# The last turn of the expert loop: order of its products and weights, and how its rows enter the combine

**Profiler page.** How to read it: one execution, slowest core, us unless ns; L and a number is a source line. 1 busy time by engine, 2 the same in 40 slices (tenths; PEclk the granted TensorE clock), 3 DMA queues, 4 the chain that set the end, 5 groups by cost and what they waited for, 6 DMA issues and landing times. The chain is left out here.

```text
span 2172.6 us, 34436 instructions
## 1 busy us (share of the span) xinstructions
PE 2092.2 (96%) x14101; PEld 1403.9 (65%) x14101; DVE 861.6 (40%) x1911; ACT 356.6 (16%) x731; POOL 104.0 (5%) x107
## 2 busy tenths in 40 slices
PE   8999999999999999999999999999999998899886
PEld 7888888868888888555555555546557444444443
DVE  3476766224766669534121111131663311111112
ACT  3321112321111130330000000012132000000001
POOL 0000000000000010000010101110000011011000
PEclk9999999999999999999999999999999999999998
DMA  8646668332576675337999999993234899999994
GB/s 302 232 174 247 237 232 290 135 117 101 211 252 251 239 249 186 140 134 297 405 423 426 426 425 424 419 395 128 108 116 175 355 378 423 424 424 426 424 412 182
DMA packets 135480, 616.03 MB, mean 284 GB/s; under 512 B 8692, under 2 KB 15916, under 8 KB 102752
## 3 DMA queue, kind: packets, MB, share of 16 engines
q1 hardware_dynamic: 123184, 584.37, 68.0%
q0 software_dynamic: 10336, 26.36, 3.5%
q10 hardware_dynamic: 1872, 4.08, 0.5%
HBM read 593.97 MB, written 29.88 MB: 287 GB/s over the span
## 5 line engine op out<-in xcount | busy, mean ns | idle before, releaser
L757 PE MATMUL T<-X,ring 128*128 128x256 f32 x1536 | 337.6, 379 | 0.7 <-ACT X L1435 0.7
L757 PEld LDWEIGHTS T<-X,ring 128*128 128x128 f32 x1536 | 291.4, 190 | 41.0 <-issue 1.6
L899 PE MATMUL T<-ring,S 128*64 128x512 f32 x1280 | 285.2, 598 | 5.0 <-DMA ring<-in_exp_w_up 5.0
L1843 DVE SCALAR_TENSOR_TENSOR S<-ring,cs,S 128x512 f32<-128x512 f32 x336 | 228.6, 746 | 0.0
L912 PE MATMUL T<-ring,S 128*32 128x256 f32 x3072 | 196.2, 408 | 26.4 <-DMA ring<-in_exp_w_up 14.2
L899 PEld LDWEIGHTS T<-ring,S 128*64 128x64 f32 x1280 | 89.7, 137 | 171.7 <-issue 168.3
L912 PEld LDWEIGHTS T<-ring,S 128*32 128x32 f32 x3072 | 100.9, 113 | 120.6 <-issue 59.8
L886 PE MATMUL T<-S 128*128 128x128 f32 x1536 | 177.7, 275 | 0.7 <-DVE S L2003 0.7
L886 PEld LDWEIGHTS T<-S 128*128 128x128 f32 x1536 | 174.2, 192 | 2.5 <-issue 1.6
L765 PE MATMUL T<-S,ring 128*128 128x256 f32 x768 | 174.8, 381 | 0.0
L765 PEld LDWEIGHTS T<-S,ring 128*128 128x128 f32 x768 | 144.9, 190 | 29.3 <-DVE S L1871 10.1
(11 more groups left out here) (379 smaller groups left out, 1915.5 us busy)
## 6 DMA issues: line engine op xcount, KB each, us to landing
ring<-in_exp_w_gate SPq DMA_DIRECT2D x64, 2048.0 KB, 14.7
ring<-in_exp_w_up SPq DMA_DIRECT2D x64, 2048.0 KB, 23.7
ring<-in_exp_w_down SPq DMA_DIRECT2D x61, 2048.0 KB, 21.5
ring<-in_ffn_w_up SPq DMA_DIRECT2D x24, 2048.0 KB, 12.7
ring<-in_mod_w SPq DMA_DIRECT2D x24, 2048.0 KB, 7.9
ring<-in_ffn_w_down SPq DMA_DIRECT2D x12, 2048.0 KB, 8.0
y_rows<-zb POOLq DMA_DIRECT2D x4, 3072.0 KB, 25.9
ring<-in_kv_w SPq DMA_DIRECT2D x4, 2048.0 KB, 15.1
```

The costliest lines, as they stand in the source:

```text
L757: ins = pe.matmul(T[:, m % 2, h * S:(h + 1) * S], w[:, k, m * P:(m + 1) * P], x1[:, k, :], start=(k == 0), stop=(k == KT - 1))
L899: ins = pe.matmul(T[c * B:(c + 1) * B, s, :].rearrange("p (g n) -> p g n", g=2), xgT[:, k, s * B:(s + 1) * B], w[:, :, k * CH + c * 256:k ...
L1843: ins = STT(out=macc[:, j, v, :], in0=w, scalar=sc, in1=macc[:, j, v, :], op0=ALU.mult, op1=ALU.add)
```

**Timings so far.**

- median of 3 runs: 2175.14 us
- profiled execution: 2174.4 us
- its span (first to last instruction): 2172.6 us
- TensorE busy: 2092.2 us
- VectorE, ScalarE busy: 861.6, 356.6 us
- read from HBM: 593.97 MB
- mean granted TensorE clock: 0.991

**Reference program.**

```python
x = x + g2 * hier_moe(h2)        # both layers of the second block
# hier_moe: a token goes to TOP_K = 2 of 32 experts, with weights w1, w2
#   y[token] = sum over its two experts e of
#     w * (silu(h @ w_gate[e]) * (h @ w_up[e])) @ w_down[e]
# w_gate, w_up: 1024 x 512; w_down: 512 x 1024, fp32
```

**Change tried.** It touches both layers.

- **SP**: in the last turn the down weights of block 0 are loaded first. Gate and up of block 1 then come in halves of 1 MB (first the first halves of both), on `half_landed[0]` and on the old semaphores. Then, after the down of block 1 of the turn before, the down weights of block 1 follow in two halves.
- **TensorE**: `down` of block 0 stands right behind its transposes, ahead of `up` of block 1, in the usual form with column halves side by side. `up` and `down` of block 1 wait for the second half of their weights midway. The weighted one-hot matrices are now made by products with the identity, for each block apart and twice, on partitions 0 to 63 and 64 to 127 (`gw2`). The rows of a block lie in `y_last` as 64 rows with columns 0 to 511 on partitions 0 to 63 and columns 512 to 1023 on partitions 64 to 127; both tiles move to `std`.
- **Sums**: `last_rows(l, v, s)` zeroes the four banks (if s = 0) and adds eight products of 64 rows x 128 x 256. For v = 0, s = 0 it stands ahead of the down of block 1. In `combine` the other `last_rows` come ahead of the gathered sums, which are now last for every group.
- **ScalarE** copies `y_last` of block 0 before its last gate, makes two copies for `gw2`, and one copy for block 1. The wait for the stores moves from ScalarE to POOL.

```diff
@@ SP
-                gate_up_at(b0, 3, r["landed"][3:5])
                 down(tl, 0, a0)
-                down(tl, 1, b0)
+                for h in range(2):
+                    for j in range(2):
+                        src = weights[j][l][ds(b0, 1)].rearrange("e (p k) n -> p (e k) n", p=P)
+                        sp_.dma_start(mslot(3 + j)[:, 4 * h:4 * h + 4, :], src[:, 4 * h:4 * h + 4, :])\
+                            .then_inc(half_landed[0] if h == 0 else r["landed"][3 + j], 16)
+                sp_.wait_ge(r["y_full"], 2 * tl + 2)
+                for f in range(0, MJ, 2):
+                    load_parts(f, f + 2, b0, mslot(5, MJ, D)[:, f:f + 2, :], r["landed"][5] if f else half_landed[1])
@@ TensorE, up (in_halves) and, in the same manner, down
                     for k in range(KT):
+                        if in_halves and k == KT // 2:
+                            for j in range(2):
+                                pe.wait_ge(sems_[j], 16 * nth_)
@@ TensorE, last turn
                 turn_hidden(tl, 0)
-                up(tl, 1, 3, second, in_front + 2 * PAIRS + 1)
+                down(tl, 0)
+                up(tl, 1, 3, second, in_front + 2 * PAIRS + 1, in_halves=True)
                 pe.wait_ge(r["gw"], l + 1)
-                for t in range(TT[l]):
-                    ins = pe.transpose(T[:, 3, t * P:(t + 1) * P], onehot[:, t, :], ident)
+                for s in range(2):
+                    for t in range(TT[l]):
+                        for n in range(2):
+                            ins = pe.matmul(T[n * B:(n + 1) * B, 3 + 3 * s, t * P:(t + 1) * P],
+                                            onehot[:, t, s * B:(s + 1) * B], ident, start=True, stop=True)
                 ins.then_inc(r["gw_full"], 1)
                 turn_hidden(tl, 1)
...
+                pe.wait_ge(r["gw_out"], l + 1)
+                pe.wait_ge(r["y_last"], 2 * l + 1)
                 pe.wait_ge(r["hT"], 2 * tl + 2)
...
+                last_rows(l, 0, 0)
+                down(tl, 1, in_halves=True)
+
+            def last_rows(l, v, s):
+
+                for kk in range(4):
+                    for n in range(2):
+                        u = u0[f"comb{l}"] + 4 * v + 2 * n + kk // 2
+                        if s == 0 and kk % 2 == 0:
+                            take(pe, u)
+                            pe.matmul(bank(u), zb[:, 0:P], zb[:, :], start=True, stop=False, skip_group_check=True)
+                        pe.matmul(pair(u)[:, kk % 2, :], y_last[n * B:(n + 1) * B, s, kk * P:(kk + 1) * P],
+                                  gw2[n * B:(n + 1) * B, s, v * S:(v + 1) * S], start=False, stop=False,
+                                  skip_group_check=True)
@@ TensorE, combine
                 for v in range(TT[l] // 2):
+                    if v > 0:
+                        last_rows(l, v, 0)
+                    pe.wait_ge(r["y_last"], 2 * l + 2)
+                    last_rows(l, v, 1)
                     pe.wait_ge(r["cb"], 4 * l + 2 * v + 2)
...
@@ ScalarE
-                for s in range(2):
-                    act.wait_ge(r["y_st"][2 * l + s], 32 * ql + 32)
-                act.sem_inc(r["y_all"], 1)
+                act.wait_ge(r["y_full"], 2 * tl + 3)
+                A(y_last[:, 0, :], T[:, 4, :], ACT.Copy).then_inc(r["y_last"], 1)
                 gate(tl, 1)
                 act.wait_ge(r["gw_full"], l + 1)
...
+                A(gw2[:, 0, 0:TT[l] * P], T[:, 3, 0:TT[l] * P], ACT.Copy)
+                A(gw2[:, 1, 0:TT[l] * P], T[:, 6, 0:TT[l] * P], ACT.Copy).then_inc(r["gw_out"], 1)
                 act.wait_ge(r["y_full"], 2 * tl + 4)
...
+                A(y_last[:, 1, :], T[:, 5, :], ACT.Copy).then_inc(r["y_last"], 1)
@@ POOL
+                ql = final_turn(pool, l, 0)
+                for s in range(2):
+                    pool.wait_ge(r["y_st"][2 * l + s], 32 * ql + 32)
+                pool.sem_inc(r["y_all"], 1)
```

More of the change, by code:

```diff
@@ L384, in build @@
         LATE, LATE_N = max(NBLK) + 2, max(NBLK) // 2 - 2 * PAIRS
-        part_landed = sems("part_landed", 2)
+        part_landed, half_landed = sems("part_landed", 2), sems("half_landed", 2)
         block = ctx.enter_context(nc.Block())
@@ L423, in build @@
         onehot = part(S1, 2560, 4, P)
-        gwT, y_last = part(S1, 0, 512), part(S1, 3072, D)
+        gw2, y_last = part(S1, 0, 2, 512), std
         g0, g1 = part(H, 0, 4, D), part(S3, 0, 4, D)
@@ L889, in turn_tokens, with up @@
                     ins.then_inc(r["tr"], 1)
-                def up(i, s, at, sems_, nth_, done="m_full"):
-                    for j in range(2):
-                        pe.wait_ge(sems_[j], 16 * nth_)
+                def up(i, s, at, sems_, nth_, done="m_full", in_halves=False):
+                    if in_halves:
+                        pe.wait_ge(half_landed[0], 32 * (l + 1))
+                    else:
+                        for j in range(2):
+                            pe.wait_ge(sems_[j], 16 * nth_)
                     pe.wait_ge(r["xT"], 2 * i + (s + 2))
@@ L939, in turn_hidden, with down @@
                     ins.then_inc(r["hT_full"], 1)
-                def down(i, s, elsewhere=False, home=0, last=True):
-                    if elsewhere:
+                def down(i, s, elsewhere=False, home=0, last=True, in_halves=False):
+                    if in_halves:
+                        pe.wait_ge(half_landed[1], 16 * (l + 1))
+                    elif elsewhere:
                         pe.sem_inc(r["landed"][3 * s + 2], 16)
@@ L953, in down @@
                     for f in range(MJ):
+                        if in_halves and f == MJ // 2:
+                            pe.wait_ge(r["landed"][3 * s + 2], 16 * i + 16)
                         off = (f % 2) * P + (f // 2) * B
@@ L1030, in experts @@
                     turn(t0 + q, 0, even, q - (PAIRS - 2), MSLOTS, odd, q - (PAIRS - 1), late=True)
[L1033 to L1039, removed]
@@ L1047, in experts @@
                 ins.then_inc(r["gw_full"], 1)
                 turn_hidden(tl, 1)
[L1049 to L1055, removed]
-                pe.wait_ge(r["hT"], 2 * tl + 2)
@@ L1057, in experts @@
[L1057 to L1060, removed]
-            def combine(l):
[L1065 to L1076, removed]
+                pe.wait_ge(r["gw_out"], l + 1)
@@ L1077, in combine @@
+            def combine(l):
                 for v in range(TT[l] // 2):
-                    u = u0[f"comb{l}"] + 4 * v
+                    if v > 0:
+                        last_rows(l, v, 0)
+                    pe.wait_ge(r["y_last"], 2 * l + 2)
+                    last_rows(l, v, 1)
                     pe.wait_ge(r["cb"], 4 * l + 2 * v + 2)
[L1080 to L1085, removed]
@@ L1086, in combine @@
                     for j in range(4):
-                        if v > 0 or j >= 2:
-                            take(pe, u + j)
+                        u = u0[f"comb{l}"] + 4 * v + j
                         for i in range(2):
[L1090 to L1094, removed]
+                            k = 2 * j + i
+                            for t in range(2):
+                                ins = pe.matmul(pair(u)[:, i, t * P:(t + 1) * P], g0[:, 2 * v + t, k * P:(k + 1) * P],
+                                                ident, start=False, stop=False, skip_group_check=True)
@@ L1097, in _ @@
+                        ins.then_inc(full[u % 4], 1)
             pe.wait_ge(s_zero, 1)
```

9 lines of the change are left out of this document (2 added, 7 removed).

**Predicted.** The weights queue was taken to bound the last up product's start, TensorE alone the time after it. Layer 0's +5.5 and layer 1's -0.7 made +4.8 us, from 2175.1 to 2179.9; 8-in-10 range 2171.0 to 2187.8.

**Effect.** Change in run time: +0.31%.

The changed kernel takes 2181.49 us in the median of 20 runs, the kernel before 2175.88 in 20 runs beside it: a ratio of 1.0031, interval 1.0024 to 1.0037. The ratio is estimated from all runs and comes to 6.8 us; the two medians differ by 5.6. The forecast was 2179.9, with +4.8 us against the kernel before. It is slower, and by a little more than the 4.4 us that can be told from no change.

The account below looks back on a forecast made before the run.

Parts of the forecast that it names:

- Layer 0, early down and up: Layer 0's last turn: the early down is hardly hidden, so the up ends at 1443.35 instead of 1440.2, +3.2 us.
- Layer 0, end of the up to end of the down: Layer 0: one-hot products, ScalarE's copies, early sums (4.8) and down (3.45) take 11.65 us, for 11.6 before.
- Layer 0, from there to the end of the combine: Layer 0 behind the last down: uncovered copy, late sums, gathered sums and second view take 16.85 us, for 14.6 before.
- Layer 1, down and up: Layer 1's last turn: wait and slow clock pay for the early down; 0.4 us for late second-half weights; +0.2 us.
- Both cost nothing: Combine: gathers keeping their place with POOL taking ScalarE's wait, and the last gate behind ScalarE's new wait, add no time.
- Layer 1, the rest: Layer 1: up's end to down's end 10.35 us (10.2 before), then to the combine's end 6.6 (7.65 before).
- Between the layers: From layer 0's combine to layer 1's last turn: work starts from TensorE's events, so layer 0's +5.5 us passes on whole.
- rival C: Layer 1's weight-paced loop swallows layer 0's 5.5 us: down to 2171.6, or 2168.9 if its slow clock goes; chance 0.24.
- DMA gap in layer 0: Weights queue in layer 0, first down loaded first: no gap, bound 1 us, falling where TensorE isn't waiting.
- Rival A: Early and late sums: 64-row products don't run side by side, 7.8 us on top, +12.6, 2187.7 us; chance 0.14.
- Rival B: TensorE's array-shape changes are free: about 24 x 0.17 = 4.1 us less, +0.7, 2175.8 us; chance 0.17.
- Rival D: Close waits lower TensorE's clock, one stretch per layer at 1.7 us each: +8.2, 2183.3 us; chance 0.05.

Follow-up runs that it names:

- e8_gathers_held: e6 with POOL in layer 1 issuing the gathers only once the last gate and up weights have landed; 2174.38 us, ratio 0.9996.
- e4_rows_apart: The changed kernel with the sums' loops swapped, all sums of one row half before the other's; 2188.95 us, ratio 1.0063.
- e1_zeros_first: The changed kernel with the four zero products of each early set put ahead of its eight sums; 2175.62 us, ratio 1.0003.
- e5: e6 with the early down undone: first down behind the up again, weights whole and in old order; 2172.80 us, ratio 0.9993.
- e7: e6 with the early down kept but the last gate, up and down weights in whole loads; 2179.62 us, ratio 1.0026.
- e9: e5 with POOL's layer-0 gathers all held until ScalarE has copied the weighted one-hot products; 2184.81 us, ratio 1.0049.
- e10: The same kernel as e5, run again to see whether its stall recurs; 2174.73 us, ratio 0.9995.
- e11: e5 with only the second view's four layer-0 gathers held until ScalarE's copy of the one-hot products; 2172.83 us, ratio 0.9989.
- e3: The changed kernel with each layer's first early set of sums, zero products included, moved behind block 1's down; 2179.48 us, ratio 1.0019.
- e2: The changed kernel without zero products, the first sum on each bank starting it; 2174.46 us, ratio 0.9996.
- e6: The changed kernel without zero products and with the first early sums behind the last down; 2173.28 us, ratio 0.9994.

**Why the prediction was right, and where it was off.**

Each step with its measured size; a start-up offset of 1.70 (layer 0) or the 6.36 at layer 1's start is taken off.

- **Layer 0, early down and up.** Predicted +3.2, the up ending at 1443.35. It ended, where the one-hot products begin, at 1445.52 - 1.70 = 1443.82, so +3.5: 0.26 of it is the wait for the second half.
- **Layer 0, end of the up to end of the down.** Predicted 11.65. The down's last slot ends at 1453.52 + 3.45 = 1456.97, 11.45 behind 1445.52. The early set was to take 4.8 and took 4.65.
- **Layer 0, from there to the end of the combine.** Predicted 16.85, measured 1473.61 - 1456.97 = 16.64.
- **Layer 1, down and up.** Predicted +0.2, measured 2144.00 - 6.36 - 2136.27 = +1.37. **This is the term that was mis-sized**, "I add 0.4 (bounds 0 and 1.2)": the second half of weights was 1.36 us late. I had priced the gathers for VectorE's work and for ScalarE's wait ("Both cost nothing") and not for the DMA engines. Before, POOL issued them at 2128.00, just when the last pair had landed; now that pair's second half is still under way. e8_gathers_held shows it: 0.28 without them, and 1.23 in e4_rows_apart, with them and a like wait in the turn before.
- **Layer 1, the rest.** Predicted 10.35 and 6.6; measured 2154.37 - 2144.00 = 10.37 and 2160.97 - 2154.37 = 6.60.
- **Between the layers.** "Passed on whole" was wrong by 0.89 us of the 7.25, which the loop of layer 1 took back. It wasn't rival C's main step, a loop paced by its weights: SP's issues in that loop stand mostly 7.1 to 8.4 us later, nearly up to its end. It was the last step of that rival, the slow clock of 2075 to 2100 that is partly lost (0.89 before, 0.93 after, 1.27 us in one product). I had put 2.75 on it and left it out of my own sum. That it and the second half's wait cancel is luck, and it is why the sum fits better than its worst term.
- **DMA gap in layer 0.** "I take no gap; the bound is 1 us" was wrong: 2.3 us of transfer were lost. The 2.6 us that I saw in hand weren't there. It was right only that it falls where TensorE hardly waits, 0.26 us.

**Rival A** (no pairs by rows) is refuted by the late sets, 1.93 us for 16 records, and by e4_rows_apart, which takes pairs away. **Rival B** (shape changes free): a zero product and its lone sum, from 1448.87 to 1449.82, take 0.95 us, as the 0.94 of the prediction has it and not 0.65. The forecast's price of 0.17 a change makes the difference of e1_zeros_first 3 x (6 x 0.17 + 0.84) = 5.6; measured are 5.2 in the three sets and 6.1 by the ratio. TensorEngine Tiling (Array Packing) in the Trainium skill, Key Properties, has a change of tiling mode drain TensorE. By that rule the pair must cost more than its 0.65, and the trace agrees, with 0.95. **Rival D** (a lower clock in emptier stretches) didn't happen in the last turns and combines of the changed kernel's profiled execution (granted 1.00 from 1436 to 1474 and from 2110 to 2161); four of its 20 executions took 2185.63 to 2187.97 us, at mean clocks of 0.989 to 0.992, and no trace shows why. It did happen in the profiled executions of e4, e5, e7, e8, e9, e10 and e11, each time behind a stretch in which TensorE had waited or run without pairs, and it cost 1.4 to 2.5 us on the product, down or set that followed. My price of 1.7 fits; a chance of 0.05 was little for something so common.

**What to carry to other kernels.**

Count changes of the array's shape as instructions: 18 of the 24, and the sums that they left alone, cost about as much as the whole loss of this change, and putting the zero products together gave it back without taking any work away. Before a load or a gather is called hidden, ask what it shares the DMA engines with at the time to which it moves: the gathers were free in the time of POOL, VectorE and ScalarE, and cost about 1 us (1.23 to 1.73 us of waiting for 0.28) through the weights that they delayed. A product moved ahead to fill a wait is worth only the wait (0.85 us here for 3.46 of work), so in a layer where TensorE hardly waits it is moved for nothing.

**What the runs showed of the hardware that I had not expected.**

- **TensorE's signals can be held up while POOL issues indirect DMAs.** In e5, e10 and e8 the copies that wait for TensorE started 5.9, 6.0 and 1.8 us after the start of the transposes, for 0.5 elsewhere, on ScalarE and VectorE together, and each time 0.9 to 1.8 us after POOL's last issue had ended. Holding POOL back removes it (e9, e11). That isn't the whole rule: in the kernel before, POOL issues from 1435.93 to 1445.66 and VectorE's copy at 1441.77 stands 0.47 us after the start of its transposes. In e5, e10 and e8, unlike there, 64-column one-hot products run during the issues. An overlap alone isn't enough: in e11 they start at 1441.72 and POOL's issue lasts to 1442.50, and the signals are on time. The condition stays open.
- **The first 33 us differ from execution to execution**, though the programs are equal there. Against the kernel before, VectorE's work at 33 us stands 1.3 to 1.5 us later in the changed kernel, e3, e5, e8 and e11, and at the same place or up to 0.4 earlier in e1, e2, e4, e6, e7, e9 and e10. e5_down_late and e10_down_late_again are the same kernel and differ by 1.8 us. It is the clock: from 25 to 30 us the granted clock is 0.77 in the changed kernel and 0.79 in e5, and 1.00 in the kernel before and e10; of the thirteen traces, just the five late ones have it below 1.00 there. So a difference of two spans is exact only between places inside them.
- **Pairs by rows form over a distance**: at the seam of e4_rows_apart the second row half's first record ran beside the fifth of the first half's eight, three records ahead of its turn.
